# Streaming the moving operand of three groups of TensorE products from its last column to its first

## The edit

In the three groups of matmuls the streamed operand is given with a step of -1, so that its last column goes first, and the result region in PSUM is given with a step of -1 too, so that each column still lands where it did. The number of matmuls, their sizes, their order, the stationary operands, the buffers and all waits are the same. The other uses of `chunk_T` and `product_T` stay as they were, the second feed-forward part's `up1` among them.

```diff
--- before.py
+++ after.py
@@ -665,10 +665,13 @@
                 return [(bank[:, tb * T:(tb + 1) * T], lambda w, src, k, tb=tb: [x[:, k, tb * P:(tb + 1) * P] for x in src],
                          lambda w, src, k: [p[:, k, :] for p in w]) for tb in range(TB)]
 
-            def product_T(out, w, c0, src):
+            def product_T(out, w, c0, src, from_last=False):
 
                 for k in range(KD):
-                    mm = three(out, [p[:, k, c0:c0 + P] for p in w], [x[:, k, :] for x in src], k == 0, k == KD - 1)
+                    lhs, rhs, to = [p[:, k, c0:c0 + P] for p in w], [x[:, k, :] for x in src], out
+                    if from_last:
+                        rhs, to = [backward(x) for x in rhs], backward(out)
+                    mm = three(to, lhs, rhs, k == 0, k == KD - 1)
                 return mm
 
             def product(out, w, src, tb, ready={}):
@@ -685,12 +688,16 @@
 
                 cur["free"] = True
 
+            def backward(x):
+
+                return x[:, ::-1]
+
             def chunk_T(stage, i, name, j, src):
 
                 w = slot(name, j)
                 bank = open_(stage, i)
                 for c in range(2):
-                    mm = product_T(bank[:, c * T:(c + 1) * T], w, c * P, src)
+                    mm = product_T(bank[:, c * T:(c + 1) * T], w, c * P, src, name == "up0")
                 close(mm)
                 free_slot()
 
@@ -977,11 +984,12 @@
                     if u == 0 and k % 2 == 0:
                         pe.wait_ge(S("xn_split"), k // 2 + 1)
                     kp = slice(k * P, (k + 1) * P)
-                    mm = pe.matmul(out, w[0][:, kp], xh[:, k, :], start=(k == 0), stop=False)
+                    x_hi, x_lo = backward(xh[:, k, :]), backward(xl[:, k, :])
+                    mm = pe.matmul(backward(out), w[0][:, kp], x_hi, start=(k == 0), stop=False)
                     if k == 0:
                         unit_done(mm, u)
-                    pe.matmul(out, w[0][:, kp], xl[:, k, :], start=False, stop=False)
-                    mm = pe.matmul(out, w[1][:, kp], xh[:, k, :], start=False, stop=(k == KD - 1))
+                    pe.matmul(backward(out), w[0][:, kp], x_lo, start=False, stop=False)
+                    mm = pe.matmul(backward(out), w[1][:, kp], x_hi, start=False, stop=(k == KD - 1))
                 return mm
 
             def spread_group(g):
@@ -1045,9 +1053,11 @@
                 tok = slice(tb * P, (tb + 1) * P)
                 c_hi, c_lo = [x[:, j, tok] for x in pair_halves(q)]
                 out, cs = banks[2 * half + tb][:, :], slice(half * 512, (half + 1) * 512)
-                first = pe.matmul(out, c_hi, w[0][:, cs], start=(c == 0), stop=False)
-                pe.matmul(out, c_hi, w[1][:, cs], start=False, stop=False)
-                mm = pe.matmul(out, c_lo, w[0][:, cs], start=False, stop=(c == P - 1))
+                w_hi, w_lo = (backward(x[:, cs]) for x in w)
+                out = backward(out)
+                first = pe.matmul(out, c_hi, w_hi, start=(c == 0), stop=False)
+                pe.matmul(out, c_hi, w_lo, start=False, stop=False)
+                mm = pe.matmul(out, c_lo, w_hi, start=False, stop=(c == P - 1))
                 if c == P - 1:
                     cur["b"] = of[2 * half + tb]
                     close(mm)
```

## The program it belongs to

```python
def peer_ffn(xn, w_pq, sub_keys1, sub_keys2, expert_down, expert_up):
    ...
        top_s, pos = lax.top_k(cand_s, P_TOPK)
        eidx = jnp.take_along_axis(cand_i, pos, axis=-1)
        g = jax.nn.softmax(top_s, axis=-1)
        u = expert_down[eidx]
        a = jax.nn.gelu(jnp.einsum('thkd,td->thk', u, xb), approximate=False)
        coef = (g * a.astype(jnp.float32)).astype(xb.dtype)
        return jnp.einsum('thk,thkd->td', coef, expert_up[eidx])

def conv_ffn(hn, w_up, conv_w, conv_b, w_down):
    s = hn.shape[1]
    u, v = jnp.split(hn @ w_up, 2, axis=-1)
    ...
    return (jax.nn.silu(uc) * v) @ w_down
```

## Where the time went without the edit

| what | value |
|---|---|
| device time, median of 3 | 1658.82 us |
| span of the profiled execution | 1656.4 us |
| TensorE matmul busy | 1638.3 us (99%), 11922 matmuls |
| TensorE weight load busy | 1530.8 us (92%) |
| VectorE busy | 1256.4 us (76%) |
| ScalarE busy | 964.8 us (58%) |
| chain that ended last, by engine | PE 86%, DVE 10%, ACT 2%, DMA 1% |
| chain, lines of the first expert pass (L980, L983, L984) | 4% each |
| chain, lines of the second expert pass (L1048, L1049, L1050) | 7% each |
| chain, the shared helper (L647, L648, L649) | 15% each |
| granted TensorE clock | 9 in tenths (90% or more) in all 40 slices of the span |
| first expert pass | first matmul at 269.4 us, last at 685.3 us |
| DMA | 323.41 MB, mean 195 GB/s |

### Profiler output for the unedited kernel

How to read it: one execution, slowest core, us unless ns; L and a number is a source line. 1 busy time by engine, 2 the same in 40 slices (tenths; PEclk the granted TensorE clock), 3 DMA queues, 4 the chain that set the end, 5 groups by cost and what they waited for, 6 DMA issues and landing times.

```text
span 1656.4 us, 30352 instructions
## 1 busy us (share of the span) xinstructions
PE 1638.3 (99%) x11922; PEld 1530.8 (92%) x11922; DVE 1256.4 (76%) x1945; ACT 964.8 (58%) x1244; POOL 243.1 (15%) x333
## 2 busy tenths in 40 slices
PE   8999999999999999999999999999999999999999
PEld 8999999999999999988888888999999888899997
DVE  6875467999999777777676777887899565779974
ACT  7786565545555777655555454786645357565542
POOL 0000000003757677310110100000000000100000
PEclk9999999999999999999999999999999999999999
DMA  8445354766555566777777776633555544345553
GB/s 307 153 153 178 105 180 140 232 228 213 188 182 190 195 204 205 270 239 242 243 242 243 239 241 226 225 129 134 197 192 191 201 163 146 128 157 203 201 190 116
DMA packets 73805, 323.41 MB, mean 195 GB/s; under 512 B 8663, under 2 KB 9047, under 8 KB 55744
## 3 DMA queue, kind: packets, MB, share of 16 engines
q1 hardware_dynamic: 58736, 285.18, 50.5%
q0 software_dynamic: 5568, 19.38, 3.8%
q10 hardware_dynamic: 9360, 16.92, 2.7%
HBM read 303.62 MB, written 17.83 MB: 194 GB/s over the span
## 4 chain that ended last, share of the span: by engine, by line
PE 86%; DVE 10%; ACT 2%; DMA 1%; issue 1%; ACTq 0%; SPq 0%; DVEq 0%
PE bank L647 15%; PE bank L649 15%; PE bank L648 15%; PE bank L1048 7%; PE bank L1049 7%; PE bank L1050 7%; PE bank L980 4%; PE bank L983 4%; PE bank L984 4%; DVE lo_u L2382 3%; DVE oh L2395 2%; PE bank L992 1%; DVE pos L2279 1%; PE bank L634 1%; DVE wlo L1997 1%
## 5 line engine op out<-in xcount | busy, mean ns | idle before, releaser
L1649 ACT ACTIVATE hi_u<-raw_u 128x1024 fp32r<-128x1024 f32 x256 | 272.0, 1063 | 250.9 <-PE bank L1048 161.0
L1997 DVE TENSOR_TENSOR wlo<-raw,whi 128x2048 fp32r<-128x2048 f32 (+1 forms) x141 | 314.7, 2232 | 100.8 <-PE bank L647 79.5
L1413 ACT ACTIVATE whi<-raw 128x2048 fp32r<-128x2048 f32 x137 | 263.2, 1921 | 72.8 <-PE bank L647 69.7
L980 PE MATMUL bank<-xh,hi_u 128*128 128x256 f32 x1024 | 290.6, 284 | 2.8 <-DVE lo_u L2382 2.3
L983 PE MATMUL bank<-xl,hi_u 128*128 128x256 f32 x1024 | 285.3, 279 | 0.0
L984 PE MATMUL bank<-xh,lo_u 128*128 128x256 f32 x1024 | 285.2, 279 | 0.0
L2382 DVE TENSOR_TENSOR lo_u<-raw_u,hi_u 128x1024 fp32r<-128x1024 f32 x192 | 238.1, 1240 | 43.5 <-PE bank L980 33.2
L647 PE MATMUL bank<-nh,whi 128*128 128x256 f32 x904 | 251.8, 279 | 0.4 <-DVE wlo L1997 0.4
L649 PE MATMUL bank<-nh,wlo 128*128 128x256 f32 x904 | 250.4, 277 | 0.0
L648 PE MATMUL bank<-nl,whi 128*128 128x256 f32 x904 | 250.4, 277 | 0.0
L1048 PE MATMUL bank<-hi_u,chi 128*128 128x512 f32 x512 | 199.5, 390 | 0.3 <-DVE lo_up L2382 0.3
(11 more groups left out here) (440 smaller groups left out, 3464.4 us busy)
## 6 DMA issues: line engine op xcount, KB each, us to landing
raw<-in_weights SPq DMA_DIRECT2D x138, 1024.0 KB, 4.8
raw_u<-in_experts SPq DMA_DIRECT2D x256, 512.0 KB, 4.2
aside<-a_out ACTq DMA_DIRECT2D x64, 256.0 KB, 3.5
a_in<-aside POOLq DMA_DIRECT2D x64, 256.0 KB, 3.7
const<-in_const SPq DMA_DIRECT2D x1, 1409.0 KB, 9.2
const<-in_const POOLq DMA_DIRECT2D x1, 1409.0 KB, 8.0
h<-in_x SPq DMA_DIRECT2D x2, 512.0 KB, 5.0
raw<-in_weights SPq DMA_DIRECT2D x2, 512.0 KB, 7.8
```

The costliest lines, as they stand in the source:

```text
L980: mm = pe.matmul(out, w[0][:, kp], xh[:, k, :], start=(k == 0), stop=False)
L1413: a(A(whi[:, n % HIGH, :], raw[:, n % RAW, :], ACT.Copy), S("weights_hi"))
L1649: a(A(hi_u[:, u % HIGH_U, :], raw_u[:, u % RAW_U, :], ACT.Copy), S("unit_high"))
L1997: v(V.tensor_tensor(wlo[:, n % LOW, place], raw[:, n % RAW, place], whi[:, n % HIGH, place].bitcast(F32), ALU.subtract), S("weights_split" ...
```

## On the chip

New time over old: 1.0102, so slower.

The changed kernel took 1675.15 us (median of 4 runs, 1674.47 to 1678.52) against 1658.49 us before: a ratio of 1.0102, with a 95% interval of 1.0084 to 1.0120. The forecast was 1650 us and faster; the kernel became 16.7 us slower.

The account below looks back on a forecast made before the run. The prediction took operand and result streaming beside the weight load, busy 92% of the span, as the only lever. From 1659 us, gains of 6 us (first pass) and 3 us (second) gave 1650 us, range 1628 to 1672 us.

Parts of the forecast that it names:

- That only the pace could change: Whole kernel: no matmul, column or wait is removed; only operand and result streaming beside the weight load can change.
- the gain of 2 ns on each matmul of the two expert passes: Expert passes: 2 ns less per short matmul of the first (6 us) and per long one of the second (3 us).
- nothing off the up-weights: Up-weights: no gain expected from their matmuls, which were put at 114 ns each.
- The two paces of the first pass: First expert pass before the change: eight early steps at 114 ns each, 17 later ones at 118 ns each.
- The suspected mechanism: Three matmul groups: operand and result stream beside a weight load busy 92% of the span; backward may meet it more often.
- The other side: Expert passes: backward reads or PSUM writes cost 4 ns on each of 4608 matmuls, 18 us, giving 1677 us; slower: chance 0.25.
- A reading error: Up-weights: the prediction read their pace as 114 ns from lines that belong to another product.

## Looking back

### Why the prediction was wrong

**The main cause.** Reading the streamed operand from its last column to its first made the matmuls of the three groups slower on average. With the operand alone backward, and the result written forward, the kernel took 1677.91 us (ratio 1.0111, 1.0087 to 1.0135), the whole loss; with the result alone backward it took 1661.58 us (1.0005 to 1.0028), and in its profiled execution both the second expert pass and the up-weights ran at the old pace. The step of a 512-column matmul went from 226.7 to 233.3 ns, which over 1536 of them is 10.2 us. The step of the up-weights went from 113.5 to 117.7 ns, 4.2 us over 1056 of them by the starts in the trace. The first pass grew by 2.4 us, from its first matmul's start to its last one's. These sum to 16.8 us, against 16.7 us between the medians.

**That only the pace could change** was right: the number of instructions, the granted clock of 1.00 and the busy times of VectorE and ScalarE stayed the same.

**The step that failed** is the gain of 2 ns on each matmul of the two expert passes: it had the wrong sign. The prediction took 2 ns off each matmul of the two expert passes and nothing off the up-weights. The 2 ns were the author's guess: no run shows a gain of that size. The two paces of the first pass (114 and 118 ns) could be read as a sign that there was something to gain, but they showed as well that the forward stream had a fast pace that it could lose. In the kernel before, 68 of the 128 units of the first pass had the fast pace; with the operand backward none had it. Measured, in place of the 2 ns less, were 2.5 ns more in the first pass, 6.7 ns more in the second and 4.3 ns more in the up-weights.

**What the runs show of the reason.** The forward stream has a fast pace, and only under conditions. Moving the coefficient buffers by 8 and 40 words and the tokens of the up-weights from -16 to 40 words against the weights (modulo 128), forward, took the steps to 231.1 and 117.4 ns and the kernel to 1668.22 us (1.0043 to 1.0089). So those places of the buffers were worth 6.7 us in the second pass and 3.8 us in the up-weights; this is read from one trace, but each of the five runs took at least 10.4 us more than the fastest run of the kernel before. With half the columns loaded as weights, forward, the steps were 230.0 and 118.7 ns. The backward stream had 233.3 ns at four of five settings of the places and 235.5 ns at the fifth, 117.7 to 119.9 ns in the up-weights, and the same 233.3 ns with half the weight load. So in these two stages most of the loss is the loss of the pace that the forward stream has at these places of the buffers: at the moved places backward is slower than forward by only 2.3 ns for 512 columns and by 0.4 ns for 256. Over the whole kernel the direction still cost 8.8 us at the moved places (1677.06 against 1668.22 us), 4.4 us of it in the first pass, where nothing was moved. That there is a place which would be as good for a backward stream was not found; that there is none is not shown.

**The suspected mechanism** was that stream and weight load meet in SBUF, and more often when backward; no run shows it. A part of it is open: with only the coefficients moved in the second pass, which TensorE uses as weights there, the three steps of a group went from 227 ns each to 234.9, 231.6 and 226.7 ns. So the place of the weights alone cost up to 8 ns of a step; whether it does so because the load meets the stream was not shown. The part on the amount of the load falls: with the load cut to half, the forward steps grew instead of shrinking, from 226.7 to 230.0 ns and from 113.5 to 118.7 ns, and the backward step of the second pass stayed at 233.3 ns. What in the chip makes the fast pace stays open.

**The other side was well priced, in part by luck.** As its strongest rival the prediction put 4 ns more on each of the 4608 expert matmuls, 18 us, which gave 1677 us. The time was 1675.15 us, but the parts were others and only their sum agreed. By that price the first pass would lose 12.3 us, the second 6.1 us and the up-weights nothing; they lost 2.4, 10.2 and 4.2 us: the second pass cost 6.7 ns a matmul, the first pass 2.5 ns, of which a good part was made up for by the steps over 150 ns, which shrank from 17.7 to 11.6 us, and the up-weights 4.3 ns. The rival had its price from the two paces of the same instruction. For the forecast gain such a pace was at hand in the first pass alone: 2 ns a matmul is what it would give if nearly all of its 60 slow units ran at the fast pace. For the second pass no row had a faster pace. The range ended at 1672 us, 3 us too low.

**A reading error** did no harm: the lines taken for the up-weights, at 1399 us, were those of a product that streams the weights, since these lines name the streamed operand first. The true up-weights had the same pace, 113.3 ns over 133 steps.

### What to carry to other kernels

If a dense stream of matmuls has two paces for one instruction, the slower is a price that a change of direction, place or load size may bring, as each of the three did here; the faster is no sign of more to gain. Before changing how an operand is read, count matmuls in a fixed stretch of a stage without gaps (1326 against 1287 in 300 us here): that shows 3% in one stage where the whole time shows 1%. And a change of a pattern that has a read side and a write side is best run with each side alone: here the read side cost 1.11% and the write side 0.16%.

### What the runs showed of the hardware

- A matmul that writes its PSUM columns from the last to the first ran at the pace of one that writes them forward, in the one profiled execution: 1325 against 1326 in 300 us. Its kernel was 0.16% slower over ten runs, which was not traced.
- A matmul that reads its streamed operand from the last column to the first took 233.3 ns instead of 226.7 ns for 512 columns in the second expert pass and 117.7 ns instead of 113.5 ns for 256 in the up-weights, with the buffers at their old places.
- At the granted clock of 1.00 the mean step at the fast pace was 226.7 ns for 512 columns in the second expert pass and 113.5 ns for 256 in the up-weights. Both are 0.44 ns a column.
- The pace is not fixed by code and places alone. In the first pass of the kernel before and of the forward one with buffers moved, which have the same TensorE code and places of its operands there, 88 of 128 units ran at 113 ns in one and at 118 ns in the other. The second layer's up-weights stream forward from the same places in all kernels. They took 121.3 us at 113.5 to 113.7 ns a step in most profiled executions, but 125.5 us at 117.75 ns, for all of their 1056 matmuls, in the profiled executions of two kernels, those that stream the tokens of the first layer's up-weights backward from 40 and from 64 words past the weights' place (512 matmuls in 60 us instead of 532, which the kernel before has in the row below). That alone is 4.2 us of spread between kernels, and one reason to compare stages and not only times.

```profile
1520.00:1580.00 60.00, 60.00 (x532) 60.00 (x531) 54.72 (x78) 30.38 (x33) 0.00 (x0) 1.00 0.55 193
```
